# A sigmoid ring of 32 slots in place of 36, more exponential, logarithm and value buffers, and redrawn engine orders

**Profile.** One profiled execution on the slowest core, in us unless ns is written; L12 is line 12 of the kernel. 1 busy time (PEld: TensorE's weight loads), 2 busy tenths in 40 slices (PEclk: granted clock), 3 DMA queues, 4 the chain that ended last, 5 costly groups with the idle time before them and its releaser, 6 DMA issues.

```text
span 1349.4 us, 26140 instructions; the slowest of 8 cores (1336.1 to 1349.4 us)
## 1 busy us (share of the span) xinstructions
PE 1286.2 (95%) x7399; PEld 549.6 (41%) x7399; DVE 1123.3 (83%) x1539; ACT 1066.4 (79%) x1324; POOL 149.8 (11%) x152
## 2 busy tenths in 40 slices
PE   4999989998999999999999999999999999999997
PEld 2444434443443344344444444444443444343433
DVE  4468866867869888988899899899899999999976
ACT  2759988886889888988977988888788889877851
POOL 2110101111101002100200110030011002001201
PEclk9999999999999999999999999999999999999999
DMA  9888978788554357344545543653555345445563
GB/s 224 188 176 166 155 133 153 180 151 180 119 171 182 121 172 239 130 134 171 201 160 187 196 157 110 227 196 130 174 181 183 118 173 192 154 136 196 203 211 121
DMA packets 85194, 227.74 MB, mean 169 GB/s; under 512 B 9152, under 2 KB 50112, under 8 KB 77888
## 3 DMA queue, kind: packets, MB, share of 16 engines
q1 hardware_dynamic: 75696, 194.09, 45.4%
q0 software_dynamic: 9360, 31.99, 12.9%
HBM read 201.01 MB, written 52.30 MB: 188 GB/s over the span
## 4 chain that ended last, share of the span: by engine, by line
PE 74%; DMA 7%; issue 6%; DVE 6%; ACT 5%; POOL 1%; DVEq 0%; ACTq 0%; SPq 0%; POOLq 0%
PE ps L748 14%; PE lp L814 10%; PE ps L849 8%; PE ps L771 8%; PE ps L701 8%; PE ps L781 7%; PE ps L741 5%; DMA U<-x 4%; PE ps L704 4%; PE ps L735 3%; ACT ring L1030 3%; PE lp L830 2%; PE lp L820 2%; DMA U<-w 1%; DVE ring L1376 1%
## 5 line engine op out<-in xcount | busy, mean ns | idle before, releaser
L1030 ACT ACTIVATE ring<-lp 128x1024 f16<-128x1024 f32 x576 | 562.6, 1029 | 103.4 <-PE lp L814 72.2
L1376 DVE TENSOR_TENSOR ring<-ring 128x1024 f16<-128x1024 f16 x516 | 352.2, 686 | 30.3 <-DVE ring L1376 23.9
L1384 DVE TENSOR_TENSOR ring<-ring,X 128x4096 f16<-128x4096 f16 x144 | 327.1, 2284 | 13.4 <-ACT X L1046 13.3
L748 PE MATMUL ps<-U 128*128 128x512 bf16 x1024 | 244.6, 380 | 1.0 <-DVE U L1122 0.9
L814 PE MATMUL lp<-q,kT 64*128 64x512 bf16 x1152 | 212.0, 408 | 17.1 <-ACT ring L1030 12.2
L701 PE MATMUL ps<-U 128*128 128x512 bf16 x768 | 182.6, 386 | 9.9 <-DVE U L1112 5.0
L849 PE MATMUL ps<-ring,dvr 128*64 128x512 f16 x1152 | 145.9, 386 | 4.0 <-DVE za L1399 2.8
L748 PEld LDWEIGHTS ps<-U 128*128 128x128 bf16 x1024 | 92.4, 98 | 127.9 <-issue 29.2
L814 PEld LDWEIGHTS lp<-q,kT 64*128 64x128 bf16 x1152 | 74.1, 138 | 157.5 <-issue 153.1
L771 PE MATMUL ps<-U 128*128 128x512 bf16 x512 | 122.2, 380 | 0.4 <-DVE U L1293 0.2
L781 PE MATMUL ps<-U 128*128 128x512 bf16 x512 | 119.1, 380 | 0.3 <-DVE U L1346 0.3
(11 more groups left out here) (89 smaller groups left out, 1320.8 us busy)
## 6 DMA issues: line engine op xcount, KB each, us to landing
U<-w_s SPq DMA_DIRECT2D x64, 768.0 KB, 4.9
U<-w_s SPq DMA_DIRECT2D x42, 1024.0 KB, 6.3
U<-x SPq DMA_DIRECT2D x60, 512.0 KB, 7.0
dvr<-dv_s SPq DMA_DIRECT2D x144, 128.0 KB, 5.3
out<-U POOLq DMA_DIRECT2D x31, 512.0 KB, 4.0
hT_s<-U SPq DMA_DIRECT2D x8, 1024.0 KB, 11.2
U<-hT_s SPq DMA_DIRECT2D x8, 1024.0 KB, 8.1
w_s<-wr POOLq DMA_DIRECT2D x16, 384.0 KB, 13.5
```

The costliest lines, as they stand in the source:

```text
L748: ins = e.matmul(ps, lhsT=w[:, o + c * 128:o + (c + 1) * 128], rhs=hT3[:, c, :], start=(c == 0), stop=(c == 7))
L1030: e.activation(out=ring[:, slot(k), :], in_=ZP[TICK["z", k] % 2], func=AF.Sigmoid, scale=-0.125).then_inc(a_sig, 1)
L1376: e.tensor_tensor(out=ring[:, slot(k), :], in0=ring[:, slot(k - 1), :], in1=ring[:, slot(k), :], op=ALU.mult).then_inc(v_pr, 1)
L1384: e.tensor_tensor(out=ring[:, k:k + 4, :], in0=ring[:, k:k + 4, :], in1=Xb[s % NX].unsqueeze(1).to_broadcast([128, 4, 1024]), op=ALU.mult) ...
```

**Timings so far.**

- time, median of 3: 1353.25 us (lowest 1352.88)
- profiled execution, its own time: 1351.01 us
- its span, slowest core: 1349.4 us (cores 1336.1 to 1349.4)
- TensorE busy: 1286.2 us, 95%
- VectorE busy: 1123.3 us, 83%
- ScalarE busy: 1066.4 us, 79%
- mean DMA rate: 169 GB/s

**Task.**

```python
h = rmsnorm(x, norm_g)                                   # x: (8, 4096, 1024)
q, k, v, z_a, u_b, v_b, z_b, g_a, g_b = split(h @ w_in)  # 4 x 512, 3 x 512, 2 x 1024
# stick-breaking attention, 8 heads of 64, causal
z = (q / 8) @ k.T
log_keep = where(before, log_sigmoid(-z), 0)
log_stick = reverse_cumsum(log_keep) - log_keep
w = where(before, exp(log_sigmoid(z) + log_stick), 0)
y_a = (w @ v) * silu(z_a)
# spatial gating in chunks of 128 positions, 8 groups of 64
y_b = gelu(u_b) * (w_s @ layernorm(gelu(v_b)) + b_s) * silu(z_b)
merged = sigmoid(g_a) * (y_a @ w_up_a) + sigmoid(g_b) * (y_b @ w_up_b)
x = rmsnorm(x + merged @ w_out, final_norm_g)
```

**Change tried.** The ring has 32 slots in place of 36. There are 4 exponential buffers in place of 3, 3 logarithm buffers in place of 2, and 10 value buffers (of four units each) in place of 6. The four order strings are drawn anew; the sequence of scores and carries inside the stream a, which is computed from NRING, changes too.

```diff
@@ -31,51 +31,50 @@
 PE_ORDER = unpacked(
-    "17f2a4f2a3f2a3faf2a3f2a5f2a6f2a28f2a4f2a6f2afa3f2a5fa2fa2fafao2a3f2afafaf2a2f2a2f2aof2a2faoa4fof2a5f"
...
-    "3f2a3f2a2o2a3f2a3fa2f2ao15f2a5f2a6f2a2oa2f2a2fo2fa2faf2a4fafa3fo5fo2f2o5f4o33f")
+    "18f2af2afa5fa5fa12fa15f2afa2fa9fafa5fa9f3af2af2afafa6fafafafoa3f2afafaf2afao2af2afaf2a3f2ao2fo2fafa4"
...
+    "a3f2a3fo2a3f2ao14fo2a2f2a2fa2fo2a2f2a2fa2f2a4f2a3fo7f4o8f3o36f")
 ACT_ORDER = unpacked(
...
 DVE_ORDER = unpacked(
...
 SP_ORDER = unpacked(
...
-    NRING = 36
+    NRING = 32
     SLOT0 = 16
-    NX = 3
-    NL = 2
-    NDV = 6
+    NX = 4
+    NL = 3
+    NDV = 10
```

More of the change, by code:

```diff
@@ L44 @@
-    "ao3f2afo2a2f2afa6fafa2f2ao2fa2f2afoa4f2a2oa2f2a10f2a9fa3f2a2fo2aoaf2af2afaoafa2f2a4fa2fa3fo2a4f2a2fo"
-    "2a2f2a2o2a3fo2a2f2a2f2a2f2a2o2a2f2a2f2a2f2a2f2a6f2afafao3f2a2fo2a2f2a2o2a2f2a2fo2a2f2a4f2a3f2a11f2a2"
-    "o5f2a2f2a3f2afo4a4faf3ao3faoaf2a4f2afo2a3f2a2of2a2o2a4f2a3f2a3f2a3f2a2f2ao5f2a2f2a2f2a6f2a2f2ao4f2ao"
-    "3f2a3f2a2o2a3f2a3fa2f2ao15f2a5f2a6f2a2oa2f2a2fo2fa2faf2a4fafa3fo5fo2f2o5f4o33f")
-ACT_ORDER = unpacked(
[L49 to L57, removed]
@@ L58 @@
-DVE_ORDER = unpacked(
[L59 to L72, removed]
@@ L73 @@
-SP_ORDER = unpacked(
[L74 to L78, removed]
+    "18f2af2afa5fa5fa12fa15f2afa2fa9fafa5fa9f3af2af2afafa6fafafafoa3f2afafaf2afao2af2afaf2a3f2ao2fo2fafa4"
@@ new lines @@
+    "f2a2f2a2f2a3f2aoa2f2afaf2aofaf2afaf2o2fafa4f2afafa2o2afa2fafafafa2f2a3f2a3f2a2o2a2f2a2f2a2f2a2fa5faf"
+    "a2fa3fa2fo2a4fo3f2a3f2aoa7f2ao2f2a6f2ao2f2a2faf2aoaf2a7f2a2fa8f2a5fa2fao2a4f2a2o2a2f2a2fao2a2f2a2f2a"
+    "3fa2o4f2a2f2a5f2a2o2a6f2a4f2a2f2a3f2a3f2a8f2a2f2ao2fo2a3faoa2f2a2f2a3fao2a4f2a2fao4f2a2fo2a2fo2a15f2"
+    "a3f2a2f2afafao4a2fo2fo4ao2fafao2a3f2a3f2a2f2a3f2a2o2a2f2a2f2a6fa2fa6f2a2f2a2o2a5f2a2f2a2o2a2f2a4f2a3"
+    "f2a2f2ao6f2a3f2a5fo12f2a4f2a4f2aoafafaoaf2afa2faoa2f3ao8f2a2f2a2fafao2a2f2a2o2a2f2a2f2aof2afaoaf2a6f"
@@ new lines @@
+    "a2fa4f2a4f2a2o2a2f2afafao2a2f2a2f2afo2a2f2ao2f2a2f2a11f2a13foa7f2aoao2afafaf2af2aoafa2fafo2afa7f2a6f"
+    "o2a2f2a6fa2fa6fo2a2f2a2o2a2fa4f2a2o2a2f2a2f2a2fa2f2a2f2afaoa2f2a7fafa4f2a9f2o6f2a5faf2afaoaf2ao2a2f2"
+    "aofa2fafao2a2f2a2f2a8fa3fa6f2o2a4f2a3f2a2f2a2o2a4f2a2f2a2f2a2o2a2f2a2f2a2f2a7fafa2fao2f2afo2a4f2a7fo"
+    "a6fa6f2a4fao2aoafaf2a2f2aoaofafa2f5a7fa4fa2fo2a3f2a2o2a2f2a2f2a2f2a2o2a2f2a2f2a2o2a2f2a2f2a2f2a2f2a6"
+    "faf2afao7f2ao2f2a3f2afao2f2afo2a2fa4fa20f2ao2f2aoa2fafaoafa2f4a4fafa2f2ao3f2a2o2a2f2a3f2a2f2afo2a3f2"
@@ new lines @@
+    "a2o2afo2a2f2a4f2a3f2a2f2a7f2a2f2ao2f2a2o2a2fa2f2a2o2a3f2a2f2a3f2a2f2a2o2a14f2a6f2a2f2a2fo2a2f2afa2f2"
+    "afaofa2f2ao2aofaf2a3f2a3fo2a2f2a3fa2o2a3f2a4f2a2f2a2o2a3f2a3f2a3f2a6fa5faf2ao2f2a2o2a4f2aof2a3f2a3f2"
+    "a3f2a3fo2a3f2ao14fo2a2f2a2fa2fo2a2f2a2fa2f2a4f2a3fo7f4o8f3o36f")
+ACT_ORDER = unpacked(
+    "6re2aeaeaear4ear3eaea2rea2eaeaerea2era3eaear10are5a2e3aeae3ae4ar2aeare2ae3ae3ae2ae4ar8are3ae4aeae3ar"
+    "4ae2aeaeaer3aeae3aeae2ar6ar6aea2e3aeaeraea2e2aeraeaeae2ar4ar3ae5a4er2a2eaeaeare5aeae6ar7are2aeae2ae2"
+    "a2e2are2aeaeaearae2ae7aeae4a2e2aeaeae2ae2a2e3ae2ae3a2e4aegr2e2grgege2gergeaear2a2e2aeae2ae9ae7aeae3a"
+    "e3ae4ae2ae3a2eae2ae2ae2ae8ar5ar3ar2aeaerea2gegrgerege2gregeaera2eae3ae2ae5ae7a2e4ae2ae6ae4ae4ae2ae2a"
+    "2e3a2e13ar5ar3ar3aereae2gegrgergeaera3erae3g2e5aeae3ae8a3eae3ae2ae3a2eae2ae5a2e9ar4ar5ar2aeraeg2e2ge"
+    "rgege2gegrar2eareaeae2ae6aeae9ae2aea2e3a3e2ae6aeae3ae2ae10ar4ar5arere2ae3gr2e2gere2gege2re2a2eae2ae6"
+    "ae2ae9a2e3a2e4ae2ae8ae2ae6ae2ae2ae2ae5ar3ar3ar4aear2aegege2gerergre2g2ereg2ea2e5a2e12a2e6aeae3ae2ae8"
+    "aeaeae2ae3aeae9ar4ar6ar4ara2eagegegrgereger2gerge2ae2a2e2ae2ae7a2e10aeae4aeae2ae2ae5ae2ae3a2e3a2e7ar"
+    "6ar4araeaer2aegegrgegrgege2rgege2a2e3a2e2ae2ae2ae7a12e4r")
@@ new lines @@
+DVE_ORDER = unpacked(
+    "5re3rer2erer2er2e2r2eprer3e2pre2r3erprerepr2e2r3e2rp2eprerperepe2rep5reper2p2eprxrpxypexepyprpeprerp"
+    "epxyp3e2prpreyxprprprepr2exe2pxpyex4pr2prpexyxp2re2p2exerpeprypepexrprprer5perp3eprper2xyxepererp2ex"
+    "er2preyer2pexrpr2p2ererpxe2pe2pr4prepeyp2r2ep2eprp2erxpepr2xprxre2pyr2erxexe2pr3pr2pepxyepxr2er2p3ep"
+    "e2rerpr4prpe2p3epxpxpxpxpyxp3e2pepx4pe2prep2rxyxprxrprp5rxp2ep5rp3rprp2rp2rerp2re3r2pr2ery2xere2rpep"
+    "ep2xr2pe4pe6pey2perpeprerxp2exrxpx2ex2pe2prper2epr4p2epe2rp2e2prprperpepeprxyrx3rp4rxrpxre6rerp3rpxr"
+    "erp4re2rp2r2p2e2r2p2e2r2pe2pe4preypxexrxpxpepe3px5prp2epere2pyrp2epxrx2exrp2er3pexpexp2rp2e5pr2er2pe"
+    "per4p3ryprp4r2p2rxrx2e4rx2rp4rex2rxre7r3e2re2rpe2pex3p2epr5pe3pe3py2r2erxepepxpxe2xpre3prepexerer2pe"
+    "2pe2p2rp2er2pr2e2p2ery4p2rx3rx2rxprpx5re3re3rp5rxerpep5rprx2ererep2rpe4pe3pepe2prpyeprpe2xexerpr2pep"
+    "epxpx2pe2pr2peprxpepepreperpe3pe4prereypexrexerpexrx2rxrx3rp2rp3r2p2rerpe2rp2rp3rpre5rprxperp2r3pepr"
+    "erp2erprepe3prye2pe2x2pxre2pepxexpxepx3prpe5pe2pr2pypre2pepeper2e2rxepxpexrperpepr2erx2eprxp2r2pxp6r"
+    "2p3rp2r2pre4rex6re3rer3p3rpe2preperpe2r2pyp2e2p2xpxepexprxexe4prxpr3pe2pe2pepre2pr2py3pepe3prep3e2r3"
+    "xepexexrerxper3prexr2p2er2prxp2r2p3rp2r2p3rp2rp2rprp2reprer2pr2prpeprp3rpeprp2ryr2xex2e2re2rexpexepx"
+    "prpxe2peprex7prpe2pe3pe3pepr2pepypep2rep2erer3xp2erxrp2ex2prperexerexprpxr2p2rp5rprpr2p3rp4rer2p2rep"
+    "rprprpe2rprpep3rprpyp2e3pr2e3x2r5xyr2er2er2er2er2er2er2er2er3e2r2ere2r2e3r")
@@ L79 @@
+SP_ORDER = unpacked(
+    "28fq4fqdq2fd4f3dfqyfqd4fyfzfqf3d2fzyfdzyfq2fd2fzf2dfy2fy4fdyzfdfq3fyzd4f2df2dfq7f2dfyq2d3fdzfdq4fz3f"
+    "yfq2fzydfqf2dfdfdfdzf4dfd11fq2dfz2fqdyd4fydfz2fdf2dyfz3fy3fyfdzdfqdf2df2d6fq4d2fd2qf2dzydfdzf2dfq2d2"
+    "fzdy3f2d2f2dfyzd9fzqfdfy3fydq2df4df2d2fd7fdf2dfzqfdfqfd2fdfd2f2dfz2fyd2f2d3fdqdqdfzfyfdzy2dfdfzyfyd3"
+    "fd2fdfdfdfz5f2dfdfdf3dqz4f2dyq2d2fz2d2fdf4dfd4fdy2fdyd2fdfdf2d2fdyfd2fd3fdfdf2dfdfz2fdfdy4f2d6f")
 BY_VECTOR = ()
```

**Forecast.** The prediction took TensorE to set the time nearly everywhere, busy 1286.2 us of a span of 1349.4. It summed 1353 - 2 (buffers) + 6 (ring) - 7 (orders) = 1350 us, range 1335 to 1367.

**Outcome.** The kernel needs nearly the same time, 0.24% more.

The changed kernel takes 1355.07 us (median of 12 runs, lowest 1353.34) against 1352.59 us before: ratio 1.0024, 95% interval 1.0013 to 1.0034. The ratio is that of the means (1355.05 and 1351.85 us) without the executions in which the cores of one die ran at a lower granted clock, and so not the quotient of the two medians. The change costs about a quarter of a per cent.

A forecast was written before the change was run, and what follows sets the result against it.

The forecast's parts named there:

- within 2%: Whole kernel: the class in which the time stays within 2% of the kernel before; chance 0.88.
- the work stays the same and only waits move: All engines: the change alters no matmuls or other work, only buffers and the order in which each engine serves its streams.
- the extra buffers remove 1 to 3 us: Waits of ScalarE and VectorE on each other: added exponential and logarithm buffers gain 1 to 3 us; TensorE waits for no value load.
- the smaller ring costs 3 to 10 us: Seven chain boundaries: fewer score tiles run ahead, 29 us of ScalarE cover goes, a tenth to a third reaches TensorE.
- The strongest counter-case of the forecast: Seven boundaries unfilled, VectorE at 94% delays scalings, most of 29 us lands on TensorE: 1380 us; over 2% slower had chance 0.07.
- the redrawn orders win back 4 to 10 us: TensorE's 36 us of gaps in the middle 1250 us and stretch in its busy time: new orders recover 4 to 10 us.
- -2 for the buffers: Term of the forecast sum for the added buffers, from a counted gain of 1 to 3 us.
- +6 for the ring: Term of the forecast sum for the smaller ring's lost lookahead, from a counted loss of 3 to 10 us.
- -7 for the orders: Term of the forecast sum for the redrawn engine orders, from a counted gain of 4 to 10 us.

**Why the prediction missed the direction.**

The forecast was 1350 us, 3 us faster; the measured pair is 1355.07 against 1352.59, ratio 1.0024. The range of 1335 to 1367 us holds the time, and "within 2%" was the likeliest class, but the sign is wrong.

**The main cause of the measured loss is waiting for a ring slot.** With all four new orders word for word, and the number of scores that run ahead of the carries (the lookahead) kept at that of 32 slots, but the ring back at 36 slots (and three exponential and two logarithm buffers, GpSimd's descriptor room halved), the kernel stood at 0.9996 of the one before, interval 0.9986 to 1.0007, where the changed kernel stands at 1.0024. In the changed kernel outputs end 11.4 us of ScalarE's idle time before sigmoids and 2.8 before a gate of the last tile, which also lives in the ring; with 36 slots and the same orders both are zero, these gates start 4.5 us earlier, and the rest, the time from the end of the second part's first tile on, is 845.9 us in place of 850.4 on core 0, 0.9 of it from the descriptor room. Matmul for matmul TensorE falls behind the kernel with 36 slots at four places, by 3.7 us in all, and each lies right behind such a wait of ScalarE: 1.1 us before a sigmoid, two of 2.8 before sigmoids, and 2.8 before the gate, which alone cost 1.4. The sum of such waits says little: the kernel before had 13.5 us of them. The exponential and logarithm buffers went back in the same step; fewer of them can only add waits, so they should not explain a gain.

**That the work stays the same and only waits move** was right: TensorE is busy 1287.0 us, before 1286.2.

**That the extra buffers remove 1 to 3 us** was wrong for two kinds and misread for the third. With three exponential and two logarithm buffers the new orders run no slower, and with four and three the scaling's wait for the exponential rose from 13.3 to 21.0 us, as it did to 21.8 with three and two: it comes with the orders and is no wait for a free buffer. The value buffers were priced at nothing because TensorE never waited for a value load before. That is true of the old order only. With six value buffers the new orders (in a ring of 36, with value loads one place later) took 1419.23 us, ratio 1.0524: SyncE, which issues all loads in one fixed order, stood up to 21.4 us at a value load with the weights behind it, where it had stood at most 6.7 before. With the new orders up to some 430 us and the old ones after it, ten value buffers and 36 slots, the time was that of the kernel before (ratio 1.0003). So the ten buffers brought nothing and were still needed by the order that was drawn for them.

**That the smaller ring costs 3 to 10 us** has the right size (some 3.6 us) by luck, as the mechanism is wrong. The forecast reached it by lookahead: 28 sigmoids fewer ahead of seven carries, a tenth to a third of whose 29 us would reach TensorE. The bubbles of ScalarE came, 9.2 to 15.5 us at the boundaries of the longest chains where 1.7 had been, but the redrawn orders fill them with projections: with this lookahead and 36 slots there is no loss. Nor would a tenth to a third have been the price without new orders: the shorter lookahead alone in the old orders, with 36 slots, took 1444.55 us beside 1349.86 for the kernel before, ratio 1.0701, as TensorE waited 43.5 us at carries for logarithms and its granted clock fell to 0.91 on the mean over the stretch of 456 us in which the loss arose. The strongest counter-case of the forecast, most of 29 us lost and 1380 us, was this mechanism, sized at a third.

**That the redrawn orders win back 4 to 10 us** is the step that failed and turned the sign: they won nothing back. With the new orders and no slot waits the rest takes 845.3 to 848.3 us on the eight cores, with the old ones 845.8 to 848.8. In the head, ahead of the end of the second part's first tile, the new orders lose: TensorE is busy some 121 of the first 150 us in place of 129, with 32 or 36 slots alike. The metric hides this loss, since two cores of the kernel before came just as late to the end of the first tile, 502.8 us against 502.1. What the new orders did do was to repair the damage that the shorter lookahead does to the old ones, some 95 us of it, and they repaired it just to zero. In the sum of the forecast the terms -2 for the buffers and -7 for the orders came to nothing, and the +6 for the ring to some 4.

What stays open is what makes some cores of the kernel before late, and why the new head is slower. In the profiled execution cores 0 and 6 are late, and two waits of TensorE show where: 2.8 and 3.4 us for ScalarE at 183 us, and 4.5 and 4.7 us for VectorE at 334 us, which the early cores 1, 3 and 5 don't have. What makes them wait isn't known; in most other executions of the same kernel 2 to 5 cores, and not the same ones, end over 8 us after the fastest. The old orders in a ring of 32 slots weren't tried. A gain for the middle core would not have shown in the time, nor did its loss.

**What to carry to other kernels.**

In a kernel with fixed orders per engine, a buffer count and the order drawn for it are one thing: reading a buffer's worth from the waits of the old order gave zero for value buffers that the new order can't do without, and working out a shorter lookahead as cover lost gave 3 to 10 us where the old orders lost 95. Read also what a wait is for before buying a buffer against it: the scaling's wait was for the exponential itself, and it was 21.0 us with four exponential buffers and 21.8 with three. Give up slots of a shared ring only after looking for everything that lives in it: here the gates of the last tile do, and one wait of 2.8 us before them cost 1.4. And look at the middle core beside the slowest: here it lost some 6 us up to the end of the second part's first tile, where the slowest lost nothing.

**What the runs showed that was not expected.**

- A kernel whose orders no longer fit pays for a gap twice: with the shorter lookahead in the old orders TensorE stood idle for up to 5.7 us at a time, and the granted clock was 0.91 on the mean over 456 us, with stretches at 0.50, where the kernel before kept 1.00 through the same work.
- Bubbles of 9 to 15 us in one stream cost nothing when another stream's work stands ready in the order, while single waits of ScalarE for an output, 1.1 to 2.8 us long, cost 0.7 to 1.4 us each where TensorE stood right behind them, and another of 2.1 us cost nothing.
- Halving the room for GpSimd's DMA descriptors to 4096 bytes did no harm; in both kernels that had it the stretch behind the last merge addition was 20.4 to 20.6 us in place of 21.3. Why stays open.
